# Conformer convolution block: norm applied behind the first projection, weight split ahead of the sigmoid, six taps moved to TensorE

### Which function is being tuned?

```python
def conformer_conv(h, w_pw1, b_pw1, w_dw, b_dw, ln_g, ln_b, w_pw2, b_pw2):
    u = h @ w_pw1 + b_pw1
    a, gate = jnp.split(u, 2, axis=-1)
    u = a * jax.nn.sigmoid(gate)
    u = lax.conv_general_dilated(
        u, w_dw[:, None, :], window_strides=(1,), padding=[(CONV_WIDTH - 1, 0)],
        dimension_numbers=("NWC", "WIO", "NWC"), feature_group_count=CONV_CHANNELS) + b_dw
    u = jax.nn.silu(layernorm(u, ln_g, ln_b))
    return u @ w_pw2 + b_pw2
```

### Which lines change?

X goes into the first projection without its token factor: ScalarE takes the gained high part of X itself as its tiles arrive, between the squares and the first weights, and the DMAs of X and of the first weights alternate on one queue. The sums of squares and the spread of the factor are made on TensorE among the products of units 0 and 1, and the factor is copied into R. VectorE multiplies each of the two banks of a unit by R on the way out of PSUM: the value into U, the gate into a gate buffer, where ScalarE takes the sigmoid in place. While it does, VectorE makes two taps (`TAPS_BESIDE_GATE`); then U = (U + bias) x gate, both from SBUF. On ScalarE the high part of the next weights stands ahead of the sigmoid, not behind it. R was one of the TAP buffers; another takes its place. TensorE has taps 4 to 30 of tile 6, not 10 to 30, and VectorE 0 to 3.

```diff
-PE_TILES = [(4, 0), (6, 10)]
+PE_TILES = [(4, 0), (6, 4)]
...
-DVE_TILES = [(0, 8, CONV_WIDTH), (2, 0, CONV_WIDTH), (3, 0, CONV_WIDTH), (6, 0, 10), (7, 0, CONV_WIDTH)]
-DVE_TAPS = [12] * 7
+DVE_TILES = [(0, 8, CONV_WIDTH), (2, 0, CONV_WIDTH), (3, 0, CONV_WIDTH), (6, 0, 4), (7, 0, CONV_WIDTH)]
+DVE_TAPS = [0, 6, 6, 7, 6, 7, 6]
...
+TAPS_BESIDE_GATE = 2
...
-MADE = [0, 2, 3, (6, 10), 7, 6]
+MADE = [0, 2, 3, (6, 4), 7, 6]
...
-        TAP = [SQ[:, 0, :], SQ[:, 1, :], STD[:], T_hid[:], T_u[:], R[:]]
+        TAP = [SQ[:, 0, :], SQ[:, 1, :], STD[:], T_hid[:], T_u[:]]
         TAP += [sb(f"TAP{i}", [P, SEQ], at=arena + 32256 + 2048 * i)[:] for i in range(5)]
+        TAP.append(sb("TAP5", [P, SEQ], at=arena + 61440)[:])
...
-            for i in (0, 2):
+            def first_tiles(i):
+
                 sp.dma_start(X[:, 2 * i:2 * i + 2, :], a["x"][:, 2 * i:2 * i + 2, :]).then_inc(x_in[i], 16)
-            sp.dma_start(vecs[:, 0:DT], a["vecs"][:, 0:DT]).then_inc(gain_in, 16)
+
+            first_tiles(0)
             sp.dma_start(W_raw[0][:, 0:FIRST_COLS], a["pw1"][0][:, 0:FIRST_COLS]).then_inc(first_in, 16)
+            first_tiles(1)
             sp.dma_start(W_raw[0][:, FIRST_COLS:2 * FIRST_COLS], a["pw1"][0][:, FIRST_COLS:2 * FIRST_COLS]).then_inc(raw_in[0], 16)
+            first_tiles(2)
+            first_tiles(3)
             load(order[0], a["pw1"], At(1))
             sp.dma_start(vecs[:, DT:n_vec], a["vecs"][:, DT:n_vec]).then_inc(vec_in, 16)
...
+            def first_sum(part):
+
+                pe.wait_ge(ss_made, (3, 6)[part])
+                for b in range(4):
+                    last = nc.tensor.matmul(AUX[0][:, b:b + 1], tokens(FIRST_SQ[(0, 4)[part]], b), ones[:, 0:1],
+                                            start=(part == 0 and b == 0), stop=(part == 1 and b == 3))
+                if part:
+                    last.then_inc(stat_ready, 1)
...
+                    pe.wait_ge(r_copied, COPIED_NORMS.index(MIX0) + 1)
...
-            zero_products(4)
-            pe.wait_ge(const_in, 16)
-            first_sum()
-            zero_products(1)
-            pe.wait_ge(r_made, MIX0 + 1)
-            token_spread(AUX[1], r_ps)
-            zero_products(3)
+            zero_products(5)
...
+                if k == 5:
+                    pe.wait_ge(const_in, 16)
+                    first_sum(0)
+            first_sum(1)
             for j in range(1, L.n):
-                pe.wait_ge(w_lo, j + 1)
-                if j >= 2:
+                if j == 1:
+                    pe.wait_ge(first_lo, 2)
+                else:
+                    pe.wait_ge(w_lo, j + 1)
                     pe.wait_ge(acc_free, j - 1)
                 for half in range(2):
                     for k in range(L.kt):
+                        if (j, half, k) == (1, 0, DT // 2):
+                            pe.wait_ge(w_lo, 2)
                         last = product(j % 2, L, half, k, H_hi, H_lo)
                         if k == L.kt - 1:
                             last.then_inc(acc_ready, 1)
+                        if (j, half, k) == (1, 0, 1):
+                            pe.wait_ge(r_made, MIX0 + 1)
+                            token_spread(AUX[1], r_ps)
             for n in range(len(PE_TAPS)):
                 conv_tap(n)
...
-            act.dma_start(X[:, 2:4, :], a["x"][:, 2:4, :]).then_inc(x_in[1], 16)
+            act.dma_start(vecs[:, 0:DT], a["vecs"][:, 0:DT]).then_inc(gain_in, 16)
             act.dma_start(cmat[:, 0:2, :], a["cmat"][:, 0:2, :]).then_inc(const_in, 16)
-            act.dma_start(X[:, 6:8, :], a["x"][:, 6:8, :]).then_inc(x_in[3], 16)
...
+            def first_hi(m):
+
+                nc.scalar.activation(H_hi[:, m, :], X[:, m, :], ACT.Copy, scale=vec("norm_mix0", m)).then_inc(h_hi_made, 1)
...
+            def first_weights(u, half, made):
+
+                cols = slice(half * FIRST_COLS, half * FIRST_COLS + FIRST_COLS)
+                nc.scalar.activation(W_hi[u][:, cols], W_raw[u][:, cols], ACT.Copy).then_inc(made, 1)
...
+            act.wait_ge(gain_in, 16)
+            act.wait_ge(x_in[0], 16)
+            first_hi(0)
+            first_hi(1)
+            act.wait_ge(first_in, 16)
+            first_weights(0, 0, w_half)
+            first_square(0)
+            first_square(1)
+            act.wait_ge(x_in[1], 16)
+            first_hi(2)
+            first_hi(3)
+            act.wait_ge(raw_in[0], 16)
+            first_weights(0, 1, w_hi)
+            first_square(2)
+            first_square(3)
...
+            act.wait_ge(x_in[3], 16)
+            first_hi(6)
+            first_hi(7)
+            act.wait_ge(raw_in[1], 16)
+            first_weights(1, 0, w_half)
+            first_square(5)
+            first_square(6)
+            first_square(7)
+            first_weights(1, 1, w_hi)
             token_std(MIX0)
-            act.wait_ge(first_in, 16)
...
+            split_hi(act, layers["pw1"], At(0))
...
-                act.wait_ge(acc_ready, 2 * j + 2)
-                if j >= 2:
-                    act.wait_ge(glu_made, j - 1)
-                nc.scalar.activation(GATE[j % 2][:], PS[2 * (j % 2) + 1][:], ACT.Sigmoid, bias=vec("b_pw1", At(DT + j))).then_inc(gate_act, 1)
+                act.wait_ge(glu_in, j + 1)
+                nc.scalar.activation(GATE[j % 2][:], GATE[j % 2][:], ACT.Sigmoid, bias=vec("b_pw1", At(DT + j))).then_inc(gate_act, 1)
...
+                if 0 < j < L.n - 1:
+                    split_hi(act, L, At(j))
                 glu_gate(j)
                 if j < L.n - 1:
-                    split_hi(act, L, At(j))
...
+            def first_h_lo(m):
 
                 dve.wait_ge(h_hi_made, m + 1)
-                nc.vector.scalar_tensor_tensor(out=H_lo[:, m, :], in0=CV[:, m, :], scalar=vec("norm_mix0", m),
+                nc.vector.scalar_tensor_tensor(out=H_lo[:, m, :], in0=X[:, m, :], scalar=vec("norm_mix0", m),
                                                in1=H_hi[:, m, :].bitcast(F32), op0=ALU.mult, op1=ALU.subtract).then_inc(h_lo_made, 1)
...
+            first_h_lo(0)
+            first_h_lo(1)
+            dve.wait_ge(w_half, 1)
+            first_w_lo(0, 0, first_lo)
+            first_pair(0)
+            first_h_lo(2)
+            first_h_lo(3)
+            dve.wait_ge(w_hi, 1)
+            first_w_lo(0, 1, w_lo)
...
+            dve.wait_ge(w_hi, 2)
+            first_w_lo(1, 1, w_lo)
             dve.wait_ge(std_made, MIX0 + 1)
             nc.vector.reciprocal(R4[:], STD4[:]).then_inc(r_made, 1)
...
-            lo_of(At(1), of_unit[1])
+            dve.wait_ge(r_ps, TOKEN_NORMS.index(MIX0) + 1)
+            nc.vector.tensor_copy(R[:], AUX[1][:]).then_inc(r_copied, 1)
+            dve.wait_ge(r_copied, COPIED_NORMS.index(MIX0) + 1)
             dve.wait_ge(vec_in, 16)
...
             for j in range(L.n):
+                value = U[:, j, HALO:HALO + SEQ]
+                dve.wait_ge(acc_ready, 2 * (L.base + j) + 1)
+                nc.vector.tensor_tensor(value, PS[2 * (j % 2)][:], R[:], ALU.mult).then_inc(glu_value, 1)
                 dve.wait_ge(acc_ready, 2 * (L.base + j) + 2)
+                nc.vector.tensor_tensor(GATE[j % 2][:], PS[2 * (j % 2) + 1][:], R[:], ALU.mult).then_inc(glu_in, 1)
+                conv(TAPS_BESIDE_GATE, j)
                 dve.wait_ge(gate_act, j + 1)
-                nc.vector.scalar_tensor_tensor(out=U[:, j, HALO:HALO + SEQ], in0=PS[2 * (j % 2)][:], scalar=vec("b_pw1", j),
+                dve.wait_ge(glu_value, VALUE0 + j + 1)
+                nc.vector.scalar_tensor_tensor(out=value, in0=value, scalar=vec("b_pw1", j),
                                                in1=GATE[j % 2][:], op0=ALU.add, op1=ALU.mult).then_inc(glu_made, 1)
                 if j < L.n - 1:
                     split_lo(L, At(j))
```

More of the change, by code:

```diff
@@ L49 @@
 Y_BASE = {MIX_POST: 0, FFN_POST: 8}
-SS_ADDS = [4, 7, 7, 7, 7, 5, 7, 5]
+SS_ADDS = [6, 7, 7, 7, 7, 5, 7, 5]
 POOL_LAST = 2
@@ L796, in zero_products @@
                     nc.tensor.matmul(PS[2][:], ZERO[:, 0:P], ZERO[:], start=True, stop=True)
-            def first_sum():
-                for k in range(DT // 2):
-                    pe.wait_ge(ss_made, k + 1)
-                    for b in range(4):
-                        last = nc.tensor.matmul(AUX[0][:, b:b + 1], tokens(FIRST_SQ[2 * k], b), ones[:, 0:1],
-                                                start=(k == 0 and b == 0), stop=(k == DT // 2 - 1 and b == 3))
-                    if k < DT // 2 - 1:
-                        zero_products(1)
-                last.then_inc(stat_ready, 1)
+            def first_sum(part):
[5 more added lines that the diff above has]
+                    last.then_inc(stat_ready, 1)
             def idle_products(bank, n):
@@ L1535, in first_square @@
                 nc.scalar.activation(FIRST_SQ[m], X[:, m, :], ACT.Square).then_inc(sq_made, 1)
-            def normed_hi(m):
-                act.wait_ge(xn_made, m + 1)
```

(28 more changed lines are left out.)

50 lines of the change are left out of this document (15 added, 35 removed).

### What did one profiled run look like?

The page is one execution under the profiler, slowest core; times in us unless marked ns, Lnnn a source line. Parts: engine busy times, 40 slices in busy tenths (PEclk is TensorE's granted clock), DMA queues, the critical chain, the costliest instruction groups (busy, mean ns, idle before and its releaser), DMA issues.

```text
span 1742.2 us, 24232 instructions
## 1 busy us (share of the span) xinstructions
PE 1713.0 (98%) x9506; PEld 1430.2 (82%) x9506; DVE 1205.4 (69%) x1652; ACT 833.2 (48%) x1380; POOL 273.4 (16%) x207
## 2 busy tenths in 40 slices
...
GB/s 182 95 55 25 127 93 102 137 59 108 98 136 70 129 67 37 93 95 98 157 49 98 118 131 90 146 89 87 61 50 92 68 82 115 91 73 96 107 98 49
DMA packets 28948, 163.45 MB, mean 94 GB/s; under 512 B 4607, under 2 KB 7947, under 8 KB 12460
## 3 DMA queue, kind: packets, MB, share of 16 engines
...
## 4 chain that ended last, share of the span: by engine, by line
PE 84%; DVE 7%; POOL 6%; ACT 2%; issue 1%; DMA 0%; POOLq 0%; ACTq 0%; DVEq 0%
PE PSUM L738 19%; PE PSUM L740 18%; PE PSUM L739 18%; PE PSUM L1007 7%; PE PSUM L1008 7%; PE PSUM L1009 7%; POOL CV L2200 4%; DVE W_lo L2339 1%; POOL ISC L2264 1%; DVE WK L2930 1%; PE PSUM L1243 1%; PE PSUM L1264 1%; PE PSUM L1255 1%; PE PSUM L1094 0%; DVE H_lo L2312 0%
## 5 line engine op out<-in xcount | busy, mean ns | idle before, releaser
L738 PE MATMUL PSUM<-H_hi,W_hi 128*128 128x512 f32 x1056 | 426.0, 403 | 7.7 <-DVE W_lo L2339 2.9
L740 PE MATMUL PSUM<-H_hi,W_lo 128*128 128x512 f32 x1056 | 411.9, 390 | 0.0
L739 PE MATMUL PSUM<-H_lo,W_hi 128*128 128x512 f32 x1056 | 411.9, 390 | 0.0
L1449 ACT ACTIVATE W_hi<-W_raw 128x2048 fp32r<-128x2048 f32 (+1 forms) x96 | 181.9, 1895 | 318.9 <-PE PSUM L740 318.9
L2339 DVE TENSOR_TENSOR W_lo<-W_raw,W_hi 128x2048 fp32r<-128x2048 f32 (+1 forms) x96 | 237.3, 2472 | 71.8 <-ACT W_hi L1449 42.3
L2152 POOL TENSOR_TENSOR SSUM<-SSUM,SQ 128x512 f32<-128x512 f32 x43 | 62.5, 1454 | 1303.6 <-ACT SQ L1516 1301.8
L738 PEld LDWEIGHTS PSUM<-H_hi,W_hi 128*128 128x128 f32 x1056 | 198.3, 188 | 69.3 <-issue 21.2
L740 PEld LDWEIGHTS PSUM<-H_hi,W_lo 128*128 128x128 f32 x1056 | 198.2, 188 | 42.5
L739 PEld LDWEIGHTS PSUM<-H_lo,W_hi 128*128 128x128 f32 x1056 | 198.5, 188 | 37.2 <-issue 1.0
L738 PE MATMUL PSUM<-HID_hi,W_hi 128*128 128x512 f32 x480 | 187.3, 390 | 1.5 <-DVE HID_lo L2504 1.4
L739 PE MATMUL PSUM<-HID_lo,W_hi 128*128 128x512 f32 x480 | 186.8, 389 | 0.0
...
## 6 DMA issues: line engine op xcount, KB each, us to landing
...
```

What stands on the lines that cost most here:

```text
L738: nc.tensor.matmul(dst[:], wh, x_hi[:, k, :], start=(k == first), stop=False)
L739: nc.tensor.matmul(dst[:], wh, x_lo[:, k, :], start=False, stop=False)
L740: return nc.tensor.matmul(dst[:], wl, x_hi[:, k, :], start=False, stop=(k == last))
L1449: i = nc.scalar.activation(W_hi[b][:, 0:n], W_raw[b][:, 0:n], ACT.Copy)
```

### How long did it take before?

| | us |
|---|---|
| device time, median of 3 runs | 1744.09 (1743.7 to 1745.18) |
| profiled execution: device time | 1744.05 |
| profiled execution: span from first to last instruction | 1742.2 |
| busy in the span: PE / DVE / ACT / POOL | 1713.0 / 1205.4 / 833.2 / 273.4 |

### What happened to the run time?

Change in run time: +0.67%.

The changed kernel takes 1755.62 us (median of four runs, 1755.47 to 1757.43) against 1744.15 before: the ratio is 1.0067, 95% interval 1.0050 to 1.0085, slower by 11.5 us. The forecast was 1758.1, its range 1749.5 to 1763. The profiled execution has a span of 1753.9 us, 11.7 more than before, and its LayerNorm starts at 163.18, 11.96 later than in the earlier trace rows. So the whole loss lies in the first 163 us, where the change is.

What follows compares the result with a forecast made beforehand. It took GpSimd's own work to bound the convolution stage, ahead of TensorE's last taps. Wait for tile 2 +11.0, unblocked add −1.2, six taps +4.3: +14.1 us, forecast 1758.1 us, range 1749.5 to 1763.

Steps and rivals of the forecast that it cites:

- The start: First projection: first product at 8.7 us, not 19.46; U of tile 0 at 28.4, not 32.92; U1 at 40.2.
- VectorE's cycle: VectorE's work per unit in the convolution stage: 11.1 us with blocked split and U, putting U7 at 109.1.
- The wait for tile 2: GpSimd's channel sum: tile 2 done at 111.2, so GpSimd waits 8 to 15 us; 11.0 us later.
- the split that no longer blocks: GpSimd ahead of TensorE's second UP_lo: last weight split already over, so an add is unblocked; 1.2 us less.
- the six taps: TensorE behind the second UP_lo: 27 taps, not 21; 18 more products cost 4.3 us, all in the path.
- VectorE's own end: VectorE's last taps: done at 157.3 us, before TensorE's sums want it at 162, so hidden.
- No added blocking: First rival: VectorE not blocked more than before, TensorE's 10.9 us a unit sets the pace; 1750.7 us, chance 0.17.
- the fourth: Rival: TensorE's clock falls while it idles ahead of the taps, costing 0 to 18.8 us; over 2 us, chance 0.06.
- The full head start: Rival: the stage moves with its first product, 10.8 us sooner less 4.3 for taps; 1737.6 us, chance 0.06.
- no wait at all: Rival: GpSimd finds tile 2 ready and VectorE's last tile binds; 1745.6 us, no change, chance 0.08.
- a late first product: Rival: the gains land late, first product at 12 instead of 8.7; 1761.4 us, chance 0.05.

Runs made afterwards that it cites:

- e10: The changed kernel with ScalarE's first 12 diagonals moved from ahead of the sigmoid of tile 1 to behind it; 1754.22 us, ratio 1.0055.
- e3: The changed kernel with the scaled value written back to its PSUM bank, so that U reads PSUM and one SBUF tile; 1752.56 us, ratio 1.0047.
- e1: The changed kernel with GpSimd's add of tile 2 moved to just ahead of its add of tile 3; 1755.55 us, ratio 1.0065.
- e2: The changed kernel with tile 6 cut at tap 10 again, six taps going from TensorE back to VectorE; 1756.72 us, ratio 1.0069.
- e4: The changed kernel without the two scalings, sigmoid and U reading PSUM and the token factor left out; 1750.24 us, ratio 1.0036.
- e6: The changed kernel with the edits of e1 and e3 together; 1749.48 us, ratio 1.0027.
- e7: The kernel of e6 with all 31 taps of tile 6 on TensorE and GpSimd writing its UP_lo six taps sooner; 1743.66 us, ratio 0.9996.
- e5: The kernel of e1 with 26 idle products between TensorE's last tap and its sums over channels; 1770.06 us, ratio 1.0150.
- e9: The kernel of e7 with the diagonals moved as in e10 and three VectorE taps moved from behind U of unit 7 into the loop; 1743.42 us.
- e11: The kernel of e1 with 7 idle products ahead of TensorE's sums over channels; 1754.54 us, ratio 1.0053.

### Why was the prediction right, and where not?

**The start** gave the times that were worked out: first product at 9.03 (8.7), U of tile 0 there at 28.3 (28.4), the sigmoid of tile 1 at 37.99 (38.1), U of tile 1 at 40.34 (40.2). For U of tile 0 the number was luck. The forecast put ScalarE's weight split and table load, 3.2 us, between R and the sigmoid. They ran beside the spread, the copy of R (done only at 25.05) and the two scalings, which were the path: ScalarE waited 0.95 us for VectorE ahead of the sigmoid. For tile 1 the path was the one forecast, ScalarE's queue; e10 shows that 3.5 us of diagonals in that queue were worth 1.9.

**VectorE's cycle** was 2.1 us too long in six units (66.8, not 68.9). Four of six splits were blocked (3.38 and 3.39), not all: the last two took 2.28, as if alone. That was a matter of where GpSimd's adds fell, as in e10 all six are blocked. U was blocked by 0.86 and 0.99 in units 1 and 2 and by 0.3 or nothing after, where I had put 0.6 each time. Against that stands a wait of 1.70 for the sigmoid of unit 6, which I had not seen. By the Trainium skill (SBUF — State Buffer, Who interferes with whom) a VectorE instruction with two SBUF inputs contends with a GpSimd one that reads SBUF; the trace agrees, up to 1.74 with two such inputs, 0.74 and 0.75 for all eight U with one (e3).

**The wait for tile 2** is the step that gave the forecast its sign, and 1.9 of the 2.5 us of the total's error lie there: the join came at 109.34, not 111.2. GpSimd's add moved by 9.1 us, not 11.0; the 1.2 us for the split that no longer blocks came as 1.3; the six taps as 4.2, not 4.3. Sum 12.0 at the LayerNorm, not 14.1.

**What the prediction had wrong** is its picture of one chain. It wrote VectorE's own end (157.3, measured 155.49) off as hidden, and so it was, by 3.4 us to the first sum. But that makes the wait a way in which the loss shows, not its price: without the wait (e1) or without the six taps (e2) the time stays, since VectorE's last tile is behind either. In the kernel before, the two ends lay close, VectorE's last tile at 146.04 and TensorE's last tap at 146.9. The change moved both: one by 16 scalings and a blocked U on VectorE, the other by six more taps on TensorE and an order of taps that leaves tile 2 behind the last U. Taking the scalings and the blocked U away gives 5.9 us back at the LayerNorm (e4), moving the add 0.8 (e1), U from PSUM and the moved add together 6.7 (e6), and tile 6 on TensorE with a sooner UP_lo the rest (e7). That two chains end together is shown by these runs; a price for each part of the change is not, as what one part costs depends on what the others leave.

**The rivals.** No added blocking (1750.7) lies 1.9 us below e3, which frees U but leaves the splits partly blocked, so it was a rival about a real cost. The clock did fall while TensorE idled, as the fourth said: the eight slow products cost some 1.6 us (8 × 0.2), all hidden under 1.8 of waiting. By the Trainium skill (TensorE: Matmul & The Clock Gate, Why this matters for your kernels) idle gaps between bursts cost throughput; the trace agrees, 0.50 when the taps begin, and in e1 the same effect lies in the path with 1.8 us. The full head start (1737.6), no wait at all (1745.6) and a late first product (1761.4) did not happen.

**Open:** why the stretch behind the LayerNorm takes up to 1.7 us more in some profiles (e2, e3, e5, e9, e11) is not settled; nor is how much each of the two edits of e7 gives.
